# Up chunks 0 to 2 with one 512-column matmul for both halves of the activations

### What is the reference?

```python
def conv_gated_ffn(h, w_up, conv_w, conv_b, w_down):
    u = h @ w_up
    C = u.shape[-1]
    u = lax.conv_general_dilated(u, conv_w[:, None, :].astype(u.dtype), window_strides=(1,),
                                 padding=[(CONV_W - 1, 0)], dimension_numbers=('NWC', 'WIO', 'NWC'),
                                 feature_group_count=C) + conv_b
    gate, val = jnp.split(u, 2, axis=-1)
    return (jax.nn.silu(gate) * val) @ w_down

def first_block(...):
    for layer in range(DEPTH):
        ...
        x = x + m @ w_o[layer]
        h = rmsnorm(x, ffn_norm[layer])
        x = x + conv_gated_ffn(h, ffn_w_up[layer], ffn_conv_w[layer], ffn_conv_b[layer], ffn_w_down[layer])
```

### Which lines change?

Chunks 0 to 2 of layers 0 to 3 become wide. A new function, first_wide, issues them K tile by K tile; for chunk 2, which takes the finished h, it takes the K tiles in the order 0, 2, 4, 1, 6, 3, 5, 7. ScalarE copies the second half of both banks of these chunks too. For chunks 0 and 1 VectorE adds the halves into u_sb and then multiplies by rstd; for chunk 2 it adds the halves in the bank, as it does for the chunks behind. Their product of gate and value goes to GpSimd, by the rule for wide chunks that is there already. In all wide chunks of layers 0 to 3, ScalarE issues a chunk's silu behind the copies of the next chunk, and no longer right behind the chunk's own convolution start.

```diff
-WIDE_UP = (range(3, FT - 1),) * 4 + (range(2, FT),)
+WIDE_UP = (range(FT - 1),) * 4 + (range(2, FT),)
...
+                    silu_behind = []
+
+                    def gate_behind():
+
+                        if silu_behind:
+                            j_, slot_ = silu_behind.pop()
+                            act.wait_ge(conv_part, j_ * 3 + (ffn * FT * 3 + 3))
+                            act.activation(cgate[:, slot_, :], cgate[:, slot_, :], ACT.Silu).then_inc(gated, 1)
+
                     def half_step(j, c, slot):
 
+                        gate_behind()
...
                         if wide:
                             for bank, to in ((pj, cgate), (val_bank, cval)):
                                 act.copy(to[:, slot, :], bank[slot][:, S:2 * S]).then_inc(half_out, 1)
+                        gate_behind()
...
-                            if wide:
+                            if wide and not raw:
...
                         split()
+                        if wide and ffn < 4:
+                            silu_behind.append((j, slot))
+                            return
...
-                                for v, bank in enumerate((pj, val_bank)):
-                                    dve.tensor_tensor(u_sb[:, 2 * j + v, :], bank[slot][:, 0:S], rstd[:, :],
+                                for v, (bank, to) in enumerate(((pj, cgate), (val_bank, cval))):
+                                    dve.wait_ge(half_out, wide_count(ffn, j) * 2 - 1 + v)
+                                    dve.tensor_tensor(u_sb[:, 2 * j + v, :], bank[slot][:, 0:S], to[:, slot, :],
+                                                      ALU.add).then_inc(half_added, 1)
+                                for v in range(2):
+                                    dve.wait_ge(half_added, added_count(ffn, j, v))
+                                    dve.tensor_tensor(u_sb[:, 2 * j + v, :], u_sb[:, 2 * j + v, :], rstd[:, :],
                                                       ALU.mult).then_inc(first_scaled, 1)
                                 split_to(weights_of(layer, c) + RING)
 
                         wide = is_wide(ffn, j)
-                        if wide:
+                        if wide and not first:
...
+            def first_wide(c, banks, app, raw, release):
+
+                chunk_ready(c)
+                slot = weight_slot(layer, c)
+                for k in (0, 2, 4, 1, 6, 3, 5, 7) if raw is None else range(DT):
+                    tiles = [w_tile(slot, k, 2 * P, t * P) for t in range(2)]
+                    if raw is None:
+                        pe.wait_ge(h_hi_done, app * DT + k + 1)
+                    else:
+                        pe.wait_ge(raw_hi, raw_count(app, k))
+                    for bank, (_, wl) in zip(banks, tiles):
+                        pe.matmul(bank[:, 0:S], wl, h_hi[:, k, :], start=k == 0, stop=False, skip_group_check=True)
+                    if raw is None:
+                        pe.wait_ge(h_lo_odd if k % 2 else h_lo_even, app * (DT // 2) + k // 2 + 1)
+                    else:
+                        pe.wait_ge(raw_lo[raw_engine(app, k)], raw_lo_count(app, k))
+                    for bank, (wh, _) in zip(banks, tiles):
+                        done = pe.matmul(bank[:, :], wh, h_both[:, k, :, :].rearrange("p a b -> p (a b)"), start=False,
+                                         stop=k == DT - 1, skip_group_check=True)
+                    if raw is not None and release and k < DT - 1:
+                        done.then_inc(raw_used, 1)
+                    if raw not in (None, "raw") and k == 4:
+                        statistic(raw)
+                done.then_inc(used, 1)
...
-                        pair(c0 + k, (pj[slot][:, 0:S], val_bank[slot][:, 0:S]), app, False, *kinds[k])
+                        if layer < 4:
+                            first_wide(c0 + k, (pj[slot], val_bank[slot]), app, *kinds[k])
+                        else:
+                            pair(c0 + k, (pj[slot][:, 0:S], val_bank[slot][:, 0:S]), app, False, *kinds[k])
```

### Where does the old version spend its time?

How to read it: one execution, slowest core, us unless ns; L and a number is a source line. 1 busy time by engine, 2 the same in 40 slices (tenths; PEclk the granted TensorE clock), 3 DMA queues, 4 the chain that set the end, 5 groups by cost and what they waited for, 6 DMA issues and landing times.

```text
span 1474.6 us, 25226 instructions
## 1 busy us (share of the span) xinstructions
PE 1463.2 (99%) x9928; PEld 1329.8 (90%) x9928; DVE 1112.1 (75%) x1877; ACT 940.5 (64%) x1600; POOL 460.4 (31%) x533
## 2 busy tenths in 40 slices
PE   8999999999999999999999999999999999999998
PEld 7999888899998888989888899998888999988888
DVE  6778899566478985786898666688986688797655
ACT  6776677457767774576677446766774568566453
POOL 2003366211133653211365321023553271022100
PEclk9999999999999999999999999999999999999999
DMA  7544565544335555471565545535655554355560
GB/s 269 184 154 150 188 226 203 197 162 152 144 117 200 204 198 199 167 232 58 200 215 204 196 170 180 178 119 199 222 203 185 173 206 180 110 209 200 177 221 34
DMA packets 39685, 264.98 MB, mean 180 GB/s; under 512 B 5247, under 2 KB 5562, under 8 KB 8976
## 3 DMA queue, kind: packets, MB, share of 16 engines
q1 hardware_dynamic: 36432, 255.54, 48.5%
q0 software_dynamic: 2992, 7.79, 2.2%
q10 hardware_dynamic: 144, 0.05, 0.0%
HBM read 262.24 MB, written 1.12 MB: 179 GB/s over the span
## 4 chain that ended last, share of the span: by engine, by line
PE 88%; DVE 6%; DMA 3%; ACT 2%; issue 1%; SPq 0%; POOL 0%; ACTq 0%; DVEq 0%
PE bank L1825 32%; PE bank L1822 16%; PE bank L1810 9%; PE bank L1811 8%; PE bank L1812 8%; PE bank L1873 5%; DVE w_lo L972 3%; PE bank L1882 2%; DMA w_raw<-w_std 2%; DVE tmp L1565 2%; PE bank L2057 1%; PE bank L2046 1%; PE bank L2038 1%; PE bank L2037 1%; PE bank L2417 1%
## 5 line engine op out<-in xcount | busy, mean ns | idle before, releaser
L972 DVE TENSOR_TENSOR w_lo<-w_raw,w_hi 128x2048 fp32r<-128x2048 f32 x239 | 550.1, 2309 | 74.5 <-ACT w_hi L425 74.4
L425 ACT CAST w_hi<-w_raw 128x2048 fp32r<-128x2048 f32 x239 | 453.3, 1905 | 47.8 <-DMA w_raw<-w_std 27.6
L1825 PE MATMUL bank<-h_both,w_hi 128*128 128x512 f32 x1472 | 462.3, 395 | 0.0
L1822 PEld LDWEIGHTS bank<-h_both,w_lo 128*128 128x128 f32 x1472 | 275.8, 188 | 68.4 <-DVE w_lo L972 3.2
L1822 PE MATMUL bank<-h_both,w_lo 128*128 128x256 f32 x1472 | 289.7, 278 | 1.8 <-DVE w_lo L972 1.4
L1825 PE MATMUL bank<-act_both,w_hi 128*128 128x512 f32 x848 | 267.4, 395 | 0.0
L1825 PEld LDWEIGHTS bank<-h_both,w_hi 128*128 128x128 f32 x1472 | 224.1, 189 | 0.0
L1822 PEld LDWEIGHTS bank<-act_both,w_lo 128*128 128x128 f32 x848 | 157.2, 188 | 34.2
L1780 POOL TENSOR_TENSOR tmp<-tmp 128x256 f32<-128x256 f32 x72 | 129.0, 1792 | 164.7 <-ACT tmp L909 164.7
L1822 PE MATMUL bank<-act_both,w_lo 128*128 128x256 f32 x848 | 170.1, 278 | 0.0
L1565 DVE SCALAR_TENSOR_TENSOR tmp<-bank,par,tmp 128x255 f32<-128x255 f32 (+1 forms) x306 | 131.6, 478 | 22.0 <-ACT tmp L905 21.9
(11 more groups left out here) (238 smaller groups left out, 2709.7 us busy)
## 6 DMA issues: line engine op xcount, KB each, us to landing
w_raw<-w_std SPq DMA_DIRECT2D x239, 1024.0 KB, 4.8
act_both<-vec_dram POOLq DMA_DIRECT2D x56, 128.0 KB, 3.4
w_raw<-w_std SPq DMA_DIRECT2D x3, 512.0 KB, 9.3
x<-xT SPq DMA_DIRECT2D x2, 512.0 KB, 6.0
out<-x SPq DMA_DIRECT2D x3, 256.0 KB, 2.2
w_raw<-w_std SPq DMA_DIRECT2D x2, 256.0 KB, 5.7
par<-params SPq DMA_DIRECT2D x1, 446.0 KB, 8.1
cst<-consts SPq DMA_DIRECT2D x1, 256.0 KB, 9.4
```

The source lines that it names most:

```text
L425: act.copy(w_hi[:, n % SLOTS, :], w_raw[:, n % RAW, :]).then_inc(hi_ready, 1)
L972: dve.tensor_tensor(w_lo[:, n % SLOTS, :], w_raw[:, n % RAW, :], w_hi[:, n % SLOTS, :].bitcast(F32), ALU.subtract).then_inc(lo_ready, 1)
L1822: pe.matmul(bank[:, 0:S], weights[k][1], moving[k][0], start=start and k == 0, stop=False, skip_group_check=True)
L1825: done = pe.matmul(bank[:, :], weights[k][0], moving[k][1], start=False, stop=stop and k == len(weights) - 1, skip_group_check=True)
```

### What were the times without the change?

| what | value |
|---|---|
| time, median of 3 runs | 1472.02 us (1471.1 to 1474.34) |
| the profiled execution | 1476.22 us, span 1474.6 us |
| granted clock of TensorE, mean | 0.998 |
| TensorE matmul busy | 1463.2 us (99%) |
| VectorE busy | 1112.1 us (75%) |
| ScalarE busy | 940.5 us (64%) |
| GpSimd busy | 460.4 us (31%) |
| chain of waits that ended last | PE 88%, DVE 6%, DMA 3%, ACT 2%, issue 1% |

### Did it help?

About level: a run takes 0.46% more time than it did.

| | before | after |
|---|---|---|
| time, median of 10 runs | 1472.34 us | 1479.32 us |
| ratio, 95% interval | 1 | 1.0046 [1.0035, 1.0057] |
| span of the profiled execution | 1474.6 us | 1477.9 us |
| TensorE matmul busy | 1463.2 us (99%) | 1461.1 us (99%) |
| TensorE's waits for w_lo ahead of wide up matmuls | 1.4 us, 4 times | 9.4 us, 8 times |

The change makes the kernel 0.46% slower, 7.0 us. The two spans differ by only 3.3 us, because the profiled execution of before was one of its longer ones and lost the difference ahead of the change: VectorE's w_lo of up chunk 1 of layer 0 starts at 131.45 us before and at 127.70 us after. From that instruction to the end it is 1474.6 - 131.45 = 1343.2 us before and 1477.9 - 127.70 = 1350.2 us after, 7.0 us more, as the medians say.

What follows compares the result with a forecast made beforehand. The prediction took TensorE to set the pace, with the chain through VectorE's w_lo and the weight DMA close behind. Matmuls -1.9, later silu -1.0 and balance +0.9 gave -2.0 us: 1470.0 us, range 1465.8 to 1475.8.

Steps and rivals of the forecast that it cites:

- The matmul term: TensorE, chunks 0 to 2 of layers 0 to 3: wide weight tiles take 0.350 us instead of 0.360, saving 1.9 us.
- The saving on VectorE: VectorE, twelve chunks: 5.0 us more work, but 6.4 us of waits for silu before the product of gate and value disappear.
- Balanced, hidden behind TensorE: VectorE's added work and saved waits, with ScalarE's 24 copies (9 us), were taken to balance behind TensorE, losing about 0.9 us.
- The later silu: Wide chunks of layers 0 to 3: issuing silu later returns about 1 us of TensorE's 1.8 us waits before wide matmuls.
- The other side: Chunks 0 to 2: VectorE waits for ScalarE's copies, some 2 us a layer, delaying w_lo; 1478 us; slower had chance 0.25.

### Why was the prediction wrong?

The forecast was 1470.0 us, 2 us faster, in a range of 1465.8 to 1475.8 us; the kernel took 1479.32 us, 7.0 us slower than 1472.34 us (ratio 1.0046 [1.0035, 1.0057]).

**The main cause.** The wide form of chunks 0 to 2 adds two adds by VectorE to each of these chunks (0.75 us a pair), with ScalarE's copies ahead of them, at a place of a layer where VectorE has no time to spare. VectorE also makes w_lo, the low part of each weight chunk, without which TensorE can't start that chunk. W_lo of chunk 5 comes 1.83 us later, and TensorE, which had 0.76 us in hand there, stops at chunk 5 for 1.27 us and again at chunk 7. Over four layers its waits for w_lo rise from 1.4 to 9.4 us. With the copies and adds cut to two columns, and the multiply behind them reading the bank as before the change, the kernel took 1472.38 us, that of before within the interval. With two idle VectorE instructions put into each of these chunks of the kernel before, and nothing else, it took 1477.38 us against 1471.96 us.

**The matmul term: right in size, not seen in the time.** The forecast took 0.010 us less a weight tile (128 x 128 weights), 1.9 us in all, "all on the path". A K tile of two weight tiles starts 0.72 us behind the one before it in the narrow form and 0.70 us in the wide one; chunks 0 to 2 of layer 0, with the sum of squares between, last 146.12 - 128.43 = 17.69 us before and 141.95 - 124.69 = 17.26 us after. That is 0.43 us a layer. But TensorE only comes sooner to a chunk whose w_lo is not ready: in layer 0 of every kernel that ran, the first matmul of chunk 7 came 12.1 to 12.5 us behind the end of w_lo of chunk 5, whichever form the matmuls had. With the copies and adds cut to two columns the kernel was no faster than before, and counted from w_lo of chunk 1 its profiled execution (1341.5 us) was as long as that of the kernel before with the later silu alone (1341.5 us).

**The saving on VectorE: the step that failed first.** The prediction put 5.0 us of added work on VectorE and let it save 6.4 us of waits for silu ahead of the product of gate and value. The added work was about right: VectorE's busy time rose from 1112.1 to 1118.1 us. The saving was not there. That wait belongs to another line and another layer: the row of the profile that it was read from said 21 instructions from 1273.3 to 1384.2 us, which is the last layer, where the change does nothing. The narrow products of layers 0 to 3 are a line of their own, twelve of them, with no idle time listed before them. So there was nothing of that size to set against the adds.

**"Balanced, hidden behind TensorE": the second.** The prediction charged the added VectorE work 0.9 us; in its place TensorE's waits for w_lo rose by 8.0 us. It looked at TensorE's small waits (1.8 us in all) as if they meant slack. They meant that TensorE was only just served. In layer 0 before, w_lo of chunk 5 ended at 154.24 + 2.28 = 156.52 us, and TensorE needed it at 146.12 us (its start of chunk 3) plus two chunks of 5.58 us (16 weight tiles of 0.349 us each), 157.28 us: 0.76 us in hand, and at chunk 7 none. The added time counts from there (times of two kernels are compared from w_lo of chunk 1, since the profiled execution of before had lost 3.75 us ahead of it). Late 1.83 us, less 0.76 us, and TensorE 0.43 us sooner: 1.5 us lost at chunk 5. The first matmul of chunk 5 came at 154.65 us, and 141.95 + 11.16 = 153.11 us would have been on time: 1.54 us. The profile calls 1.27 us of it idle, for the greater part since a matmul's modelled end reaches over the start of the next (a pair of 512-column matmuls is 0.63 us long, with 0.47 us from its start to that of the next pair). From w_lo of chunk 1 of layer 0 to the end, the profile after is 7.0 us longer, as the medians are.

**Where VectorE's 1.83 us come from**, by its timeline in layer 0. Adds and the waits of VectorE that belong to them (for the copies, and for the start of the convolution behind the adds of chunk 2): 0.94 us in chunk 0, 0.67 in chunk 1, 1.06 in chunk 2, 2.67 us together. The two products that VectorE no longer does ahead of this point, with the waits at them, give back about 1.0 us. What VectorE loses beside GpSimd moved, and hardly grew: before, w_lo of chunks 3 and 4 and the taps of chunk 0 (the taps are the steps of the convolution) were 0.5 to 0.6 us longer each; after, the multiply of chunk 0 is 0.77 us longer and the taps of chunk 1 1.1 us. With GpSimd's products of chunks 0 to 2 cut to two columns, w_lo of chunk 5 came 0.49 us sooner and TensorE's wait fell by 0.48 us, but the kernel still took 1478.56 us: GpSimd's next instructions ran beside the taps instead.

**The later silu: right in kind.** Alone it left the kernel at 1471.38 us (ratio 0.9995 [0.9983, 1.0006]), with TensorE's waits for w_lo down from 1.4 to 0.2 us; a gain of 1 us, as forecast, is neither shown nor excluded. In the changed kernel it matters more: without it the kernel took 1485.23 us. ScalarE's copies of chunk 1 then stand behind the silu of chunk 0, and VectorE waits 0.76 us for them in layer 0; that accounts for a part of the difference.

**The other side was named, right in size and half right in its reason.** The prediction's strongest counter-case was that VectorE waits at chunks 0 to 2 for ScalarE's copies, w_lo comes some 2 us later a layer, and the kernel takes 1478 us; slower got a chance of 0.25. The late w_lo (1.83 us) and the time came so. But VectorE waited for the copies only 0.27 us in chunks 0 to 2 of layer 0; the rest is its own added work, net of the products it lost. That the number came so near is in part luck.

**The wait at chunk 7.** The end of w_lo of chunk 5 releases a weight DMA; ScalarE's cast of what it brings, its copies, VectorE's taps and w_lo of chunk 7 follow in a chain. So the lateness is handed on. The wait was larger in layer 1 (2.01 us) than in the others (0.58 to 0.97 us) because that DMA took 6.13 us there, against 4.72 to 5.09 us; the rest of the chain took 7.34 to 7.36 us in each layer. Why the DMA took longer stays open.

### What carries over to other kernels?

An engine that is 99% busy with waits of a few tenths of a microsecond may be served just in time, as here. Before work is moved to the engine that serves it, read for the next few deliveries when each is ready and when it is needed, and charge the added work against that slack, and not against the mean load (VectorE's 75%). A matmul form with fewer instructions but the same columns gained about 3% on its matmuls here, and paid for it with an eviction of twice the width; with the evicting engines behind, the narrow form was the cheaper one. When a wait is counted as a saving, check by the first and last start of its row that it lies in the stage that the change touches.

### What did the runs show of the hardware?

VectorE and GpSimd held each other up: GpSimd's product of 128x2 elements lasted 2.59 us, until VectorE's w_lo beside it was over, and 0.20 us where VectorE had one operand in PSUM (chunk 1 of the same layer). In the changed kernel VectorE's taps from SBUF went up to 0.97 us, at a median of 0.48 us; its 306 taps that read the bank, in PSUM, never took more than 0.49 us. Making one of the two instructions shorter moved the collision on to the next one, and saved 0.49 us where 1.1 us were expected. The Trainium skill says of this, in "SBUF — State Buffer", section "SBUF: two separate sides", that VectorE and GpSimd share a pair of ports as an exclusive lock, held for the whole instruction by GpSimd or by a VectorE instruction with two SBUF inputs, so that the other fully blocks; the 2.59 us agree.

TensorE's busy share was 99% in the kernel before and in the changed one, though the second lost 7.0 us at it, which is less than half a percent. What told was TensorE's list of waits for w_lo, 1.4 against 9.4 us. The Trainium skill says, in "Perfetto Trace Analysis", section "Identifying the Most-Contended Engine", that TensorE's matmul busy share is not a good measure of how close a kernel is to its roofline; two kernels 7.0 us apart at the same 99% fit that, though no run here measures the distance to a roofline.
